# Latent attention: places of the low parts and outputs, order of the work on ScalarE and VectorE, last sum, early tables

## The diff under test

- The low parts of the queries had one tile of six places, `q_lo`. They now lie in three tiles of two places (`q_lo_near`, `q_lo_far`, `q_lo`), listed by head in `q_rest`.
- `o_raw` and `r_bc` have two places each, by `p % 2`; ScalarE copies the output of a pair after the first two exponentials of the next pair.
- The retention's copies (`leading`), the Fourier copies and their waits stand later in ScalarE's order; `peak(2p+3, 3)`, `totals` and `last_powers` are moved in TensorE's.
- On VectorE the two halves of `normalised(3)` are apart, and the parts of `finish` (now `inverse`, `divided`, `leading_o`, `rest_of_o`) and the low parts of queries stand between the maxima.
- The last two additions of the last pair's exponentials are on VectorE (`last_sum`) instead of GpSimd.
- Small activations on one column (`table`) stand where the function tables are to be loaded: Silu at the start of the section and after the attention, Exp ahead of the last square.
- The reciprocals stay 128x512.

```diff
@@ -232,15 +232,20 @@
-        q_lo = sb("q_lo", [P, 6, LAT], F32R, phase)
+        q_lo = sb("q_lo", [P, 2, LAT], F32R, phase)
+        r_bc = sb("r_bc", [P, 2, LAT], F32, phase)
+        q_lo_near = sb("q_lo_near", [P, 2, LAT], F32R, phase)
 ...
         sb("four_gap", [P, 2 * TOK], F32, phase)
-        r_bc = sb("r_bc", [P, LAT], F32, phase)
-        o_raw = sb("o_raw", [P, LAT], F32, phase)
-        sb("qq_gap", [P, 1280], F32, phase)
+        o_raw = sb("o_raw", [P, 2, LAT], F32, phase)
+        sb("qq_gap", [P, 256], F32, phase)
+        q_lo_far = sb("q_lo_far", [P, 2, LAT], F32R, phase)
 ...
+        q_rest = [q_lo_near[:, 0, :], q_lo_near[:, 1, :], q_lo_far[:, 0, :], q_lo_far[:, 1, :],
+                  q_lo[:, 0, :], q_lo[:, 1, :], q_lo_near[:, 0, :], q_lo_near[:, 1, :]]
@@ -1110,7 +1116,7 @@
                     mm(S_OUT[e], kp[:, p // 2, P * t:P * t + P], qq[:, n % 6, :], True, False)
-                    mm(S_OUT[e], kx[0:HD + 2, p // 2, P * t:P * t + P], q_lo[0:HD + 2, (n + 4) % 6, :], False, True).then_inc(s_done, 1)
+                    mm(S_OUT[e], kx[0:HD + 2, p // 2, P * t:P * t + P], q_rest[n][0:HD + 2, :], False, True).then_inc(s_done, 1)
@@ -1124,7 +1130,10 @@
                 def totals(p):
-                    pe.wait_ge(p_added, 40 * L + 10 * p + 10)
+                    pe.wait_ge(p_added, 38 * L + (10 * p + 10 if p < 3 else 38))
+                    if p == 3:
+                        pe.wait_ge(last_added, 2 * L + 2)
@@ -1142,24 +1151,22 @@
                         if p < 3:
-                            if t < 2:
-                                peak(2 * p + 2, 2 * t)
-                                peak(2 * p + 2, 2 * t + 1)
-                            elif t == 2:
-                                peak(2 * p + 3, 0)
-                                peak(2 * p + 3, 1)
+                            if t < 3:
+                                peak(2 * p + 2 + t // 2, 2 * (t % 2))
+                                peak(2 * p + 2 + t // 2, 2 * (t % 2) + 1)
 ...
                                 peak(2 * p + 3, 2)
-                                peak(2 * p + 3, 3)
+                        if p == 0 and t == 2:
+                            last_powers("by3", range(4))
+                        if p and t == 1:
+                            totals(p - 1)
 ...
                             values(p, t - 1)
-                        if p == 0 and t == 1:
-                            last_powers("by3", range(4))
-                        if p == 0 and t == 2:
+                        if p == 0 and t == 5:
                             last_powers("by4", [4])
-                        if p and t == 3:
-                            totals(p - 1)
+                        if p < 3 and t == 4:
+                            peak(2 * p + 3, 3)
@@ -1464,29 +1471,34 @@
                     act.wait_ge(c_done, NC * L + C_USE[f"nt{n}"] + 1)
-                    chain.link(act.activation(q_lo[HD:HD + 2, (n + 4) % 6, :], PC[0:2, 0:LAT], ACT.Copy))
+                    chain.link(act.activation(q_rest[n][HD:HD + 2, :], PC[0:2, 0:LAT], ACT.Copy))
 ...
                     act.wait_ge(nt_done, (HEADS - 2) * L + n - 1)
-                    act.activation(q_lo[HD:HD + 2, (n + 4) % 6, :], M_OUT[n % 2][0:2, 0:LAT], ACT.Copy).then_inc(nt_ok, 1)
+                    act.activation(q_rest[n][HD:HD + 2, :], M_OUT[n % 2][0:2, 0:LAT], ACT.Copy).then_inc(nt_ok, 1)
 ...
                         act.wait_ge(pv_done, 24 * L + 6 * p0 + t0 + 1)
-                        act.wait_ge(p_added, 40 * L + added(p0, t0, e))
+                        act.wait_ge(p_added, 38 * L + added(p0, t0, e))
 ...
                     act.wait_ge(pv_done, 24 * L + 6 * p + 6)
-                    if p:
-                        act.wait_ge(o_ok, 4 * L + p)
-                    act.activation(o_raw[:, :], O_OUT, ACT.Copy).then_inc(o_taken, 1)
+                    if p >= 2:
+                        act.wait_ge(o_ok, 4 * L + p - 1)
+                    act.activation(o_raw[:, p % 2, :], O_OUT, ACT.Copy).then_inc(o_taken, 1)
+                def table(f):
+                    act.activation(rsc[:, 0:1], cst("unit"), f)
                 chain.clear()
+                table(ACT.Silu)
@@ -1512,32 +1524,39 @@
                 leading_q(2)
+                leading_q(3)
 ...
                 gate_out(3)
+                table(ACT.Exp)
+                act.activation(act_hi[:, 0:4, 0:CTX], oc_sb.rearrange("p (t n) -> p t n", t=4), ACT.Copy).then_inc(oc_hi, 1)
                 squared(3)
-                act.activation(act_hi[:, 0:4, 0:CTX], oc_sb.rearrange("p (t n) -> p t n", t=4), ACT.Copy).then_inc(oc_hi, 1)
-                leading_q(3)
                 chain.clear()
-                act.wait_ge(oc_ok, L + 1)
 ...
                     for t in range(NKT):
+                        if p == 0 and t == 1:
+                            act.wait_ge(oc_ok, L + 1)
 ...
                         exps(p, t, 1)
-                        if p == 0 and t == 0:
+                        if p and t == 0:
+                            take_output(p - 1)
+                        if p == 0 and t < 2:
+                            leading_q(4 + t)
+                        if p == 0 and t == 4:
                             leading(0)
-                        if p == 0 and t == 2:
+                        if p == 1 and t == 0:
                             leading(1)
-                            act.wait_ge(ret_sum, 2 * L + 2)
-                        if p == 1 and t == 1:
-                            for n in range(2):
-                                act.activation(act_hi[:, 6 + n, :], four_sb[:, n, :], ACT.Copy).then_inc(four_hi, 1)
-                        if t < 2 and p < 2:
-                            leading_q(2 * p + 4 + t)
+                        if p == 1 and t in (1, 2):
+                            leading_q(5 + t)
+                        if p == 2 and t in (1, 2):
+                            act.activation(act_hi[:, 5 + t, :], four_sb[:, t - 1, :], ACT.Copy).then_inc(four_hi, 1)
                         if t == 3 and p < 3:
+                            if p == 1:
+                                act.wait_ge(ret_sum, 2 * L + 2)
 ...
                         peaks_in(2 * p + 3)
-                    take_output(p)
+                take_output(3)
+                table(ACT.Silu)
@@ -1917,12 +1936,11 @@
                     dve.wait_ge(d_done, ND * L + D_USE[f"by{s}"] + 1)
-                    if s < 3:
-                        tell(dve.tensor_tensor(o_n[t][r], o_n[t][r], PD[:, 0:TOK], ALU.mult), d_free)
-                    else:
-                        tell(dve.tensor_tensor(o_n[t][r][:, 0:512], o_n[t][r][:, 0:512], PD[:, 512:1024], ALU.mult), d_free)
-                        dve.wait_ge(d_done, ND * L + D_USE["by4"] + 1)
-                        tell(dve.tensor_tensor(o_n[t][r][:, 512:TOK], o_n[t][r][:, 512:TOK], PD[:, 512:512 + P], ALU.mult), d_free)
+                    tell(dve.tensor_tensor(o_n[t][r], o_n[t][r], PD[:, 0:TOK], ALU.mult), d_free)
+                def last_normalised(name, lo, hi):
+                    dve.wait_ge(d_done, ND * L + D_USE[name] + 1)
+                    tell(dve.tensor_tensor(o_n[1][1][:, lo:hi], o_n[1][1][:, lo:hi], PD[:, 512:512 + hi - lo], ALU.mult), d_free)
@@ -1936,7 +1954,7 @@
                     dve.wait_ge(qhi_ok, HEADS * L + n + 1)
-                    dve.tensor_tensor(q_lo[0:HD, (n + 4) % 6, :], qT[rows_, p, CTX:TOK], qq[rows_, n % 6, :].bitcast(F32),
+                    dve.tensor_tensor(q_rest[n][0:HD, :], qT[rows_, p, CTX:TOK], qq[rows_, n % 6, :].bitcast(F32),
@@ -1957,21 +1975,33 @@
-                def peaks(p):
-                    for e in range(2):
-                        for b in range(4):
-                            maximum(2 * p + e, b)
-                        shifts(2 * p + e)
-                def finish(p):
+                def inverse(p):
                     dve.wait_ge(tot_done, 4 * L + p + 1)
-                    dve.reciprocal(r_bc[:, :], SUM_OUT).then_inc(tot_read, 1)
-                    dve.wait_ge(tot_read, 4 * L + p + 1)
+                    tell(dve.reciprocal(r_bc[:, p % 2, :], SUM_OUT), tot_read)
+                def divided(p):
                     dve.wait_ge(o_taken, 4 * L + p + 1)
-                    chain.link(dve.tensor_tensor(o_raw[:, :], o_raw[:, :], r_bc[:, :], ALU.mult))
-                    chain.link(dve.tensor_copy(act_hi[:, p, CTX:TOK], o_raw[:, :]))
-                    dve.tensor_tensor(act_lo[:, p, CTX:TOK], o_raw[:, :], act_hi[:, p, CTX:TOK].bitcast(F32),
+                    o = o_raw[:, p % 2, :]
+                    chain.link(dve.tensor_tensor(o, o, r_bc[:, p % 2, :], ALU.mult))
+                def leading_o(p):
+                    chain.link(dve.tensor_copy(act_hi[:, p, CTX:TOK], o_raw[:, p % 2, :]))
+                def rest_of_o(p):
+                    dve.tensor_tensor(act_lo[:, p, CTX:TOK], o_raw[:, p % 2, :], act_hi[:, p, CTX:TOK].bitcast(F32),
 ...
+                def rest_of_four(t):
```

(75 more changed lines are left out.)

## The program it belongs to

```python
def _layer(x, mod, lp, ctx=None):
    ...
    h = _rms_norm(x, norm1_w) * (1.0 + sc1) + sh1
    q, k, v, rq, rk, rv, gf, gb, fx = jnp.split(h @ w_in, split_pts, axis=-1)
    ...
    attn = _blocked_gqa(q, k_all, v_all)        # 8 query heads, 2 key heads of width 64
    ret = (jax.nn.silu(gf) * _head_group_norm(o_f)
           + jax.nn.silu(gb) * _head_group_norm(o_b))
    four = _fourier_mix(fx)
    mixed = jnp.concatenate([attn, ret, four], axis=-1) @ w_out
    x = x + g1 * mixed
    ...

def _blocked_gqa(q, k, v):                       # per block of 128 queries
    s = jnp.einsum('bqgrd,bkgd->bgrqk', q_blk, k) * scale
    p = jax.nn.softmax(s, axis=-1)
    return jnp.einsum('bgrqk,bkgd->bqgrd', p, v)
```

## Where the time went without the edit

| | before |
|---|---|
| time, median of 3 runs | 1818.56 us (1808.79 to 1820.46) |
| profiled execution | 1817.71 us |
| its span | 1815.9 us |
| granted TensorE clock, mean | 0.965 |
| PE busy | 1708.1 us (94%) |
| DVE busy | 970.3 us (53%) |
| ACT busy | 562.9 us (31%) |
| POOL busy | 157.9 us (9%) |

### One profiled run, no edit

How to read it: one execution, slowest core, us unless ns; L and a number is a source line. 1 busy time by engine, 2 the same in 40 slices (tenths; PEclk the granted TensorE clock), 3 DMA queues, 4 the chain that set the end, 5 groups by cost and what they waited for, 6 DMA issues and landing times.

```text
span 1815.9 us, 32353 instructions
## 1 busy us (share of the span) xinstructions
PE 1708.1 (94%) x11874; PEld 1543.9 (85%) x11874; DVE 970.3 (53%) x1440; ACT 562.9 (31%) x998; POOL 157.9 (9%) x128
## 2 busy tenths in 40 slices
PE   5998998899999999999979899988999999999997
PEld 3887884379999999999978788745999999999996
DVE  3534544757764365446653255565576536553655
ACT  2412224424331233223332132443343313321331
POOL 0010004620000000000001000254000000000000
PEclk8999997899999999999989999989999999999997
DMA  8553501022324322322234443101122222222222
GB/s 315 172 189 113 181 19 53 1 76 70 117 69 139 94 86 76 116 70 64 76 94 149 175 140 117 53 1 53 59 82 70 81 81 63 77 70 70 71 68 70
DMA packets 169295, 169.71 MB, mean 93 GB/s; under 512 B 10340, under 2 KB 154204, under 8 KB 168284
## 3 DMA queue, kind: packets, MB, share of 16 engines
q1 hardware_dynamic: 166876, 159.81, 27.6%
q0 software_dynamic: 2304, 8.39, 1.3%
HBM read 159.78 MB, written 8.39 MB: 93 GB/s over the span
## 4 chain that ended last, share of the span: by engine, by line
PE 55%; issue 32%; DVE 7%; DMA 2%; ACT 1%; SPq 1%; POOL 0%; DVEq 0%; POOLq 0%; ACTq 0%
PE psum L547 54%; DMA m_stage<-in_w_mod_dram 1%; DVE act_lo L1688 1%; DVE r_bc L1968 1%; DVE tn L1681 1%; DMA rows<-in_x_sample_dram 0%; ACT pt L1481 0%; DVE mx L1798 0%; DVE mx L1946 0%; DVE y_t L2250 0%; DVE act_hi L1972 0%; POOL x L2280 0%; DVE rows L2254 0%; DVE x L1778 0%; DVE o_raw L1971 0%
## 5 line engine op out<-in xcount | busy, mean ns | idle before, releaser
L547 PE MATMUL psum<-act_hi,w_hi 128*128 128x320 f32 x2048 | 494.7, 313 | 10.8 <-DVE act_lo L1688 8.3
L547 PE MATMUL psum<-act_lo,w_hi 128*128 128x320 f32 x2048 | 489.1, 310 | 0.0
L547 PE MATMUL psum<-act_hi,w_lo 128*128 128x320 f32 x2048 | 489.1, 310 | 0.0
L547 PEld LDWEIGHTS psum<-act_hi,w_hi 128*128 128x128 f32 x2048 | 348.1, 189 | 19.0 <-issue 15.5
L547 PEld LDWEIGHTS psum<-act_lo,w_hi 128*128 128x128 f32 x2048 | 349.5, 189 | 0.0
L547 PEld LDWEIGHTS psum<-act_hi,w_lo 128*128 128x128 f32 x2048 | 349.1, 189 | 0.0
L1312 ACT ACTIVATE w_hi<-w_stage 128x1024 fp32r<-128x1024 f32 x184 | 185.4, 1048 | 216.7 <-PE psum L547 152.3
L1667 DVE TENSOR_TENSOR w_lo<-w_stage,w_hi 128x1024 fp32r<-128x1024 f32 x192 | 227.4, 1222 | 35.2 <-ACT w_hi L1312 23.7
L547 PE MATMUL psum<-g_hi,w_hi 128*128 128x320 f32 x704 | 161.6, 310 | 6.6 <-DVE g_lo L2223 6.6
L547 PE MATMUL psum<-g_lo,w_hi 128*128 128x320 f32 x704 | 160.9, 309 | 0.0
L547 PE MATMUL psum<-g_hi,w_lo 128*128 128x320 f32 x704 | 160.8, 309 | 0.0
(11 more groups left out here) (253 smaller groups left out, 1930.5 us busy)
## 6 DMA issues: line engine op xcount, KB each, us to landing
w_stage<-in_w_up_dram SPq DMA_DIRECT2D x176, 256.0 KB, 3.5
m_stage<-in_w_mod_dram SPq DMA_DIRECT2D x64, 512.0 KB, 4.6
w_stage<-in_w_down_dram SPq DMA_DIRECT2D x80, 256.0 KB, 3.3
w_stage<-in_w_in_dram SPq DMA_DIRECT2D x72, 256.0 KB, 5.2
w_stage<-in_w_out_dram SPq DMA_DIRECT2D x32, 256.0 KB, 3.7
m_next<-in_w_mod_dram POOLq DMA_DIRECT2D x16, 512.0 KB, 5.6
m_pre_a<-in_w_mod_dram SPq DMA_DIRECT2D x10, 512.0 KB, 13.2
x_keep<-x SPq DMA_DIRECT2D x2, 2560.0 KB, 11.9
```

What stands on the lines that cost most here:

```text
L547: return pe.matmul(out, lhs, rhs, start=start, stop=stop, skip_group_check=True)
```

## A guess before measuring

It took TensorE to set the pace where the change acts, often waiting and losing clock afterwards. Terms summed to 8.5 us per layer, 17 in all: 1818.6 - 17 = 1801.6; predicted 1801.5 us, range 1788 to 1813.

## On the chip

The edit saved 1.0% of the run time.

| | before | changed |
|---|---|---|
| time, median of 6 runs | 1816.31 us (1808.79 to 1820.46) | 1796.93 us (1794.34 to 1800.59) |
| ratio | | 0.9898, 95% interval 0.9873 to 0.9922 |
| span of the profiled execution | 1815.9 us | 1793.1 us |
| granted TensorE clock, mean | 0.965 | 0.978 |
| PE busy / DVE busy | 1708.1 / 970.3 us | 1688.9 / 976.7 us |

What follows compares the result with a forecast made beforehand.

Steps and rivals of the forecast that it cites:

- Table load off the path: Ahead of the first exponential in each layer: the exponential's 1.28 us table load moves into ScalarE's idle time, -1.3 us.
- Retention off the chain: Before the fourth score tile: ScalarE's 3.24 us stand and maxima queued behind normalisation go; -2.7 us, -1 for clock, per layer.
- The forecast's own row: Second layer, first head pair (1163 to 1187): 17.77 us of TensorE work in 24 us at granted clock 0.78.
- Two output places: Attention output copy: ScalarE's 2.41 us wait goes; -2 us at the last pair, about -1 one pair earlier, per layer.
- Last sum on VectorE: End of the last pair: final sum on VectorE instead of GpSimd shortens the last 2.04 us wait, -0.5 us per layer.
- The way to end slower: Three pairs, two layers: held-back maxima cost 1.5 us each, most gains lost, about 1825 us; no chance of its own given.

## Looking back

### Why the sum came out and its terms did not

**The main cause.** The measured gain is the first pair of heads, in which TensorE no longer waits on a chain with the end of the retention and so keeps its clock. That pair went from 33.7 and 30.9 us in the two layers to 20.7 and 20.7, which is 23.2 us; the whole kernel gained 19.4. With the first pair's order put back in full (the place of the retention's last stages on TensorE, ScalarE and VectorE, the last maxima product, and the table load with ScalarE's copies ahead of the first exponential) and everything else left as changed, the pair took 30.0 and 31.9 us and the kernel 1822.6 us against 1796.9 for the change and 1817.6 for the kernel before. All other parts, the new places in memory among them, together gave nothing net: pairs two to four with the way to the projection took 125.8 us of both layers before and 127.9 after.

**Three edits on one chain.** Before, ScalarE waited 3.24 us for the retention's low part in front of the fourth tile's exponentials; behind these it copies the negated maxima; and TensorE had already queued a maxima product that needs that copy, so it stood 2.7 us, after 1.7 us for a maximum queued behind the retention's normalisation on VectorE and 1.6 us for the first exponential. With only the retention's last stages put back in their old places the pair took 25.4 and 25.7 us; with only the maxima product put back, 20.9 and 20.9; with both, and the table load with those copies, 30.0 and 31.9. Of what this last step added in layer 2, 4.0 us lie in the fourth tile, where the maxima product stands, and 1.7 in the first, where the table load is.

**Point by point**

- *Table load off the path, 1.3 us a layer:* the size is nearly right, and the load was not tested alone. The step from the first tile to the second went from 4.8 us to 3.05, and was 4.8 and 5.0 with the first pair's old order. But two copies of ScalarE, of 0.62 and 1.27 us, stood ahead of the first exponential beside the load, and were moved and put back with it. TensorE's wait for that exponential was 1.57 us, so the load's 1.28 could account for all but 0.3 of it (an estimate). The load is still there, ahead of the first scores. The Trainium skill, "ScalarE: Activation LUTs", section "What ACT_TABLE_LOAD costs", gives about 1283 ns for the load, with which the trace agrees, and about 2.66 us with its drain. The trace shows no such drain around this load: the copy ahead of it ended at 1166.14, the load ran from 1166.16 to 1167.44 and the exponential began at 1167.45.
- *Retention off the chain, 2.7 us of wait and 1 us of clock:* right in mechanism, and the term of the sum that was mis-sized. Beside the first tile's 1.7 us, the first pair gained 11.3 and 8.5 us a layer, not 3.7. The wait for the negated maxima was counted in the idle time, but not that another edit, the later maxima product, was needed to remove it. The clock was worth far more than 1 us: TensorE's idle time in the pair fell by 4.8 and 5.0 us and the pair by 13.0 and 10.2, which leaves 8.2 and 5.2 for the same matmuls, busy for 27.7 and 24.7 us before and 19.5 after. The granted clock bounds it: its mean over the pair was 0.70 and 0.78 before and 1.00 after, and 0.30 of 33.7 us is 10.1, 0.22 of 30.9 is 6.8. The forecast's own row would have bounded it too: it took 1163 to 1187 for the first pair, which ends at 1194.6, and 0.22 of those 24 us is already 5.3.
- *Two output places, 2 us at the last pair and 1 at the one before:* both waits vanished (TensorE's of 2.04 us became 0.38, and the one of 1.3 at the third pair is gone), but not by the places. With one place the last pair took 17.8 and 18.0 us against 17.9 and 17.8. The copy now comes after two exponentials of the next pair, 1.55 us behind its first scores, and VectorE ends the previous low part 1.66 us earlier against them. By an estimate from these times either would have removed most of ScalarE's wait of 2.41 us; which did was not separated.
- *Last sum on VectorE, 0.5 us:* the wait that it was to shorten grew, from 2.04 to 3.00 us. Against the pair's first scores, TensorE now ends the last pair's products 3.2 us sooner and the additions end only 2.3 us sooner. GpSimd's six additions there took 1.65 us each on the mean, where the six before the change took 1.39: VectorE's Fourier rest now stands beside them too. Against the same kernel with the last two sums on GpSimd the move is worth more than said, 1.2 us of wait and 2 us a layer in all.
- *The way to end slower, a finer order on VectorE that holds back the maxima:* forecast as a rival, and it happened, beside the gain instead of in its place. The second pair went from 18.8 us in both layers to 23.0 and 24.2. A 3.35 us reciprocal now stands between two maxima, and TensorE waits 2.4 us and then runs at a mean clock of 0.93 and 0.86 over the pair. This term is missing in the sum. Moving the reciprocal behind three more maxima removed that wait and brought one of 3.2 us elsewhere; the kernel took 1791.7 us, with an interval that overlaps the changed kernel's. Neither place is free, with VectorE busy for 18 us of the second pair.

So 1801.5 us was near 1796.9 in good part by luck: a gain sized at less than half and a loss left out offset each other. Before, VectorE took all eight maxima of the second pair first and only then the reciprocal; the division and split behind it ran into the third pair, where TensorE waited 1.3 us for an exponential and 1.2 for a maximum and the pair took 24.1 us against 18.8. The change moves such waits forward more than it removes them: the two pairs together took 85.8 us of both layers before and 92.2 after (88.6 to 97.6 in the other traces that leave the reciprocal where the change has it), and the last pair gives 4.5 back.

### What to carry to other kernels

In a pipeline bound by TensorE, price a wait with the matmuls after it: here 5 us fewer of waits in a stretch were worth 10 to 13. That price is a range and not a number: the same 2.4 us wait of the second pair was followed, in one and the same trace, by a mean clock of 0.86 over the pair in one layer and of 1.00 in the other. When a reordering seems to remove several waits, follow the queue of each engine through all of them, since one edit may hold the gain of another. Before a second buffer is given to a copy, see whether the copy can be issued later or its reader end sooner; here the buffer bought nothing. Work put into an engine's idle slots must fit between the results that the bound engine waits for.

### What the runs showed of the hardware

Some of VectorE's operations take much longer beside GpSimd's additions. These rows of the kernel before are the same three operations on 128x512 (minimum, median, maximum in ns); at the end of layer 2, after GpSimd's last addition, they took 0.69, 0.43 and 0.69 us:

```profile
L1971 DVE TENSOR_TENSOR o_raw<-o_raw,r_bc x8: 692/1217/1221, 330.0 to 1261.0; 128x512 f32<-128x512 f32 x8
L1972 DVE CAST act_hi<-o_raw x8: 427/1378/1382, 331.3 to 1261.7; 128x512 fp32r<-128x512 f32 x8
L1973 DVE TENSOR_TENSOR act_lo<-o_raw,act_hi x8: 691/1644/1661, 332.7 to 1262.2; 128x512 fp32r<-128x512 f32 x8
```

The change moved the Fourier rest (128x640) from a gap between such additions into their midst, and its median went from 812 to 1898 ns (before, then changed):

```profile
L2040 DVE TENSOR_TENSOR act_lo<-four_sb,act_hi x4: 811/812/812, 334.3 to 1215.6; 128x640 fp32r<-128x640 f32 x4
```

```profile
L1996 DVE TENSOR_TENSOR act_lo<-four_sb,act_hi x4: 1893/1898/1903, 354.9 to 1229.4; 128x640 fp32r<-128x640 f32 x4
```

The two in layer 2, 3.7 us in all, stand just ahead of the last additions on VectorE. The Trainium skill, "SBUF — State Buffer", section "Who interferes with whom", says that a VectorE instruction with two SBUF inputs and a GpSimd one that reads SBUF exclude each other for a whole instruction. By that rule, the operation waits for up to one addition of 1.26 us, and the trace agrees: 1898 less 812 is 1.09 us. The additions pay as well: the six beside these operations took 1.28 to 1.86 us each, against 1.26 for the shortest in the trace. The cast above has one input and also lengthened, from 0.43 to 1.38 us; no run here separates its cause.
